# Weighted expert rows added straight to the token rows in memory, in place of an expert buffer that is filled, written and gathered back

## The chip, the cores and the metric

The kernel runs on one NeuronCore of a Trainium2 chip. The metric is the device time of one launch in microseconds (us). The time before is 2746.78 us, the median of three runs (2743.92 to 2747.47).

The core has five engines that run their own instruction streams and meet only at semaphores: TensorE (PE, with PEld for its weight loads), VectorE (DVE), ScalarE (ACT), GpSimd (POOL) and SyncE (SP). SP and POOL issue the transfers; 16 DMA engines carry them out, in two queues here: q1 for what SP issues, q0 for what POOL issues.

## The reference, cut to what matters

Two blocks are computed one after the other on 512 tokens of width 1024. The change touches only the last part of the second one, a mixture of experts: each token chooses 8 of 64 experts, each expert is a small gated network of width 256, and what the chosen experts return is weighted and summed per token.

```python
gw = jnp.take_along_axis(scores, top_e, axis=1)
gw = gw / jnp.sum(gw, axis=-1, keepdims=True) * ROUTED_SCALE
...
def step(y, blk):
    tok, wt, e = blk
    out = swiglu(hf[tok], exp_gate[e], exp_up[e], exp_down[e])
    return y.at[tok].add(out.astype(F32) * wt[:, None]), None
y, _ = lax.scan(step, jnp.zeros((T, D), F32), ...)
shared = swiglu(hf, sh_gate, sh_up, sh_down)
return (y.astype(h.dtype) + shared).reshape(B, S, D)
...
x = x + g2 * moe_ffn(h2, ...)
return rms_norm_2(x, final_g)
```

Everything is in 32-bit floats.

## The kernel before, in words

The program is a list of phases. Each is a block in which every engine has its own instruction list, and all engines meet at a barrier where a block ends. Four phases matter here.

**`phase_recur`** (its first block, lines 1464 to 1609). While the other engines work on the recurrence, SP copies `K.res` 18 times into the memory buffer `expert_out` (lines 1470 to 1472), 2 MB a time, so that every row of it that a later gather could touch holds finite numbers. SP waits for the last copy before it comes to the barrier.

**`phase_route`** chooses the experts and gives each of the 4096 pairs of a token and an expert a slot. Slots come in blocks of 128 rows, and blocks in trips of three: blocks 0 and 1 of a trip belong to one expert each, block 2 is split between two experts, 64 rows each. So a trip uses weights of four experts ("lanes" 0 to 3). PE turns one-hot rows (`within`, and `place`, which carries the token's number) into the list of the token of every slot, by 32 matrix products of 96 columns (line 2000). DVE makes `place` for it (line 2171), and then the weights `K.weight` of the pairs (lines 2176 to 2182).

**`phase_experts`** is a loop of 17 trips, three steps each (`steps`, line 2216; two trips are written out, 15 are a hardware loop). In step `s`:

- PE turns the token rows of the next block (line 2270), multiplies this block by its gate and up weights (line 2292), multiplies the block before by its down weights (line 2283), and turns the hidden rows (line 2299).
- ACT and DVE take the results out of PSUM. `move_out` copies the two halves of a finished block (128 rows of 1024) into one of three places of `out`. It waits until the store that used this place has landed.
- POOL issues, in this order: the gather of the next block's token rows (`gather`, line 2369), the load of gate and up weights (`load`, line 2383, `in_exp_gu`, 2 MB for a lane) as soon as PE has done with them three blocks earlier, and the load of the down weights (`in_exp_down`, 1 MB for a lane) under the same condition. Block 2 has two lanes, so two loads of each. A load whose lane keeps its expert moves nothing, since its row numbers lie out of bounds. POOL runs its list in order, so whatever one instruction waits for, the loads behind it wait for too. The tiny `TENSOR_TENSOR` and `COPY` instructions on one column carry the waits and copy the row numbers.
- SP stores the 128 finished rows, 512 KB, to `expert_out` (line 2408).

**`phase_combine`** gathers, for each of four tiles of 128 tokens, 8 rows per token from `expert_out` (32 gathers of 512 KB by POOL, line 2434). PE adds the shared expert and the first three (lines 2443, 2449), DVE the other five (line 2464, 128x1024 each), all weighted. Then come the gate, the residual, the final norm (lines 2468 to 2476 with ACT's 2485 and 2487) and the stores.

## Time and profile before

| what | value |
|---|---|
| median of the runs | 2746.78 us |
| the profiled execution | 2757.87 us |
| its span, first to last instruction | 2756.1 us |
| mean granted TensorE clock over the span | 0.919 |
| PE busy, of the span | 2372.7 us, 86% |
| POOL busy, of the span | 399.6 us, 14% |
| DMA over the span | 439.96 MB, mean 160 GB/s |
| `phase_experts`, from its first instruction to its last | 2066.6 to 2687.3 us |
| `phase_combine`, to the end of the span | 2687.3 to 2756.1 us |

The profiled execution takes 1.8 us more than its span and is 11.1 us slower than the median of the runs. PE is busy in nearly all of the expert loop, so its average over the whole program says little about any one stage; the rows further down are therefore taken stage by stage. An engine's idle time is named by what ended it: `<-PE psum L2283` means that an instruction waited for line 2283 on PE.

### The profile page before, as it was taken

To read this page: it belongs to the slowest core of one execution; us is meant where nothing else is said; L and a number is where in the kernel's file an instruction comes from. 1 tells how busy PE (TensorE), PEld (TensorE's weight loads), DVE (VectorE), ACT (ScalarE), POOL (GpSimd) and SP (SyncE) were. 2 spreads that over 40 slices of the span, in tenths; PEclk is the share of its full clock that TensorE was granted. 3 is DMA by queue.
4 is the path that set the end of the run, shared out by engine and by line. 5 is a ranking of instruction groups with operands and counts; after the bars stand their busy time and mean duration, and the time that the engine had idled before them with its cause. 6 is when DMAs were issued, how large, how long until landed. Compare 5 with 4: busy or idle time off the path is not lost. (4 is left out here: it accounts for less than half of the span.)

```text
span 2756.1 us, 23237 instructions
## 1 busy us (share of the span) xinstructions
PE 2372.7 (86%) x8683; PEld 1216.6 (44%) x8683; DVE 908.7 (33%) x1540; ACT 491.0 (18%) x879; POOL 399.6 (14%) x776
## 2 busy tenths in 40 slices
PE   6999998999989699961636898898887999999995
PEld 3444644434434244420315888343453444444442
DVE  3448732222210400049873333111381111111116
ACT  1014621111100010011433222010111111111111
POOL 0004003100000000000001000000005444444425
PEclk9999999999999899975768999999898999999997
DMA  8512005454221202120192000221208999999877
GB/s 331 206 39 77 1 1 199 153 180 156 84 107 61 77 33 90 61 69 0 34 416 117 1 1 1 92 92 61 84 1 329 389 422 349 392 372 398 345 286 282
DMA packets 65806, 439.96 MB, mean 160 GB/s; under 512 B 11922, under 2 KB 12578, under 8 KB 40640
## 3 DMA queue, kind: packets, MB, share of 16 engines
q0 software_dynamic: 35744, 252.85, 23.3%
q1 hardware_dynamic: 29984, 186.04, 17.6%
q8 instruction: 53, 0.87, 0.1%
q14 instruction: 25, 0.20, 0.0%
HBM read 412.08 MB, written 71.33 MB: 175 GB/s over the span
## 5 line engine op out<-in xcount | busy, mean ns | idle before, releaser
L2292 PE MATMUL psum<-arena 128*64 128x512 f32 (+1 forms) x1088 | 361.7, 596 | 0.0
L927 PE MATMUL psum<-arena 128*128 128x512 f32 x704 | 305.7, 594 | 2.1 <-PEq L858 2.1
L2292 PEld LDWEIGHTS psum<-arena 128*64 128x64 f32 (+1 forms) x1088 | 139.1, 164 | 186.0 <-issue 186.0
L927 PEld LDWEIGHTS psum<-arena 128*128 128x128 f32 x704 | 132.7, 190 | 175.3 <-issue 175.3
L2283 PE MATMUL psum<-arena 128*64 128x512 f32 (+1 forms) x544 | 186.2, 598 | 1.2 <-ACT arena L2325 1.2
L1814 PE MATMUL psum<-arena 128*128 128x512 f32 x384 | 167.6, 599 | 11.4 <-DMA arena<-in_w_gates 11.4
L1144 PE MATMUL psum<-arena 128*128 128x512 f32 x384 | 166.8, 597 | 1.9 <-ACTq L1187 1.9
L1056 PE MATMUL psum<-arena 128*128 128x512 f32 x352 | 153.3, 599 | 7.0 <-PEq L157 7.0
L986 DVE SCALAR_TENSOR_TENSOR arena<-psum,arena 128x511 f32<-128x511 f32 x88 | 66.0, 750 | 253.3 <-ACT arena L961 251.7
L2353 DVE TENSOR_TENSOR arena<-arena,psum 128x256 f32<-128x256 f32 x51 | 21.5, 421 | 342.2 <-ACT arena L2321 342.2
L1654 PE MATMUL psum<-arena 128*128 128x128 f32 x1024 | 126.2, 285 | 7.8 <-DVE arena L1734 7.8
L1654 PEld LDWEIGHTS psum<-arena 128*128 128x128 f32 x1024 | 122.2, 198 | 11.5 <-DVE arena L1734 8.5
L833 PE MATMUL psum<-arena 128*128 128x512 f32 x256 | 115.8, 616 | 8.8 <-DMA arena<-in_w_out 8.0
L1814 PEld LDWEIGHTS psum<-arena 128*128 128x128 f32 x384 | 73.7, 193 | 104.0 <-issue 92.4
L2283 PEld LDWEIGHTS psum<-arena 128*64 128x64 f32 (+1 forms) x544 | 68.5, 163 | 113.2 <-issue 111.8
L1144 PEld LDWEIGHTS psum<-arena 128*128 128x128 f32 x384 | 73.5, 192 | 94.6 <-issue 92.5
L1056 PEld LDWEIGHTS psum<-arena 128*128 128x128 f32 x352 | 67.6, 192 | 92.8 <-issue 92.8
L393 DVE SCALAR_TENSOR_TENSOR arena<-arena 128x512 f32<-128x512 f32 x120 | 95.1, 836 | 11.4 <-PEq L429 10.1
L833 PEld LDWEIGHTS psum<-arena 128*128 128x128 f32 x256 | 50.5, 198 | 73.6 <-issue 73.6
L2347 DVE COPY arena<-psum 128x512 f32<-128x512 f32 x51 | 35.3, 692 | 139.0 <-PE psum L2283 139.0
L961 ACT ACTIVATE arena<-psum,arena 128x512 f32<-128x512 f32 x44 | 34.2, 777 | 262.6 <-PE psum L927 262.6
L245 PE MATMUL psum<-arena 128*32 128x512 f32 x384 | 56.2, 711 | 25.4 <-DMA arena<-in_w_ada 25.4
(487 smaller groups left out, 2916.5 us busy)
## 6 DMA issues: line engine op xcount, KB each, us to landing
scratch_expert_out<-arena SPq DMA_DIRECT2D x18, 2048.0 KB, 22.9
scratch_expert_out<-arena SPq DMA_DIRECT2D x51, 512.0 KB, 9.5
arena<-in_w_ada SPq DMA_DIRECT2D x12, 2048.0 KB, 14.8
arena<-in_ada_w POOLq DMA_DIRECT2D x12, 2048.0 KB, 8.4
arena<-in_w_up SPq DMA_DIRECT2D x22, 1024.0 KB, 5.0
arena<-in_w_in SPq DMA_DIRECT2D x9, 2048.0 KB, 8.0
arena<-in_w_down SPq DMA_DIRECT2D x5, 2048.0 KB, 7.9
arena<-in_w_gates SPq DMA_DIRECT2D x4, 2048.0 KB, 8.1
```

The lines of the kernel that those rows point to most:

```text
L245: last = pe.matmul(bank[32 * j:32 * j + 32, :], vec[:, k, :], w[:, 512 * k:512 * k + 512], start=(r == 0), stop=(r == 1))
L393: K.tap.by(dve.scalar_tensor_tensor(out=conv[:, k, :], in0=x, scalar=w, in1=conv[:, k, :], op0=ALU.mult, op1=ALU.add))
L833: last = pe.matmul(K.bank[2 * t + half], lhs[:, k, P * t:P * t + P], slots[k // per][:, k % per, 512 * half:512 * half + 512], start=(k == ...
L927: last = pe.matmul(K.bank[2 * (n % 3) + half], w[:, k, P * half:P * half + P], K.h[:, k, :], start=(k == 0), stop=(k == KD - 1))
L986: link(dve, dve.scalar_tensor_tensor(out=c[:, to], in0=u[:, fr], scalar=taps[:, n, 4 * half + tap:4 * half + tap + 1], in1=c[:, to], op0=A ...
L1056: last = pe.matmul(K.bank[2 * t + half], K.hmid[:, k, P * t:P * t + P], w[:, k % per, 512 * half:512 * half + 512], start=(k == 0), stop=( ...
L1144: last = pe.matmul(K.bank[4 * s + b], w[:, k, P * b:P * b + P], K.h[:, k, :], start=(k == 0), stop=(k == KD - 1))
L1654: last = pe.matmul(out, a, inv[right][:, g, C * h:C * h + C], start=True, stop=True)
L1814: last = pe.matmul(K.bank[n % 8], w[:, k, at:at + P], src[:, k, :], start=(k == 0), stop=(k == inner - 1))
L2283: last = pe.matmul(K.bank[5 + half][r, :], ht[:, b, P * k + r.start:P * k + r.stop], down[:, lane, D * k + 512 * half:D * k + 512 * half + ...
L2292: last = pe.matmul(K.bank[2 + s][r, :], xt[:, s, P * k + r.start:P * k + r.stop], gu[:, lane, 2 * E_FF * k:2 * E_FF * (k + 1)], start=(k = ...
L2347: dve.tensor_copy(out[:, (s - 1) % U, 512:D], K.bank[6]).then_inc(out_dve.sem, 1)
```

## The change

The buffer `expert_out` is gone. In its place is `moe`, 512 rows of 1024, one for each token.

- `phase_recur` no longer fills anything.
- `phase_route` computes `K.weight` ahead of `place`, and `place` gets a second part that carries the weights; the 32 products for the list have 192 columns in place of 96. Out of them come `K.row_weight` (the weight of every slot), `K.home` and `K.home2` (the token row of every slot, with rows 64 to 127 of a split block moved out of bounds in `home`, and rows 0 to 63 in `home2`).
- `phase_experts`: SP stores the shared expert's 512 rows to `moe` first, and POOL waits for that ahead of its first trip. ACT and DVE multiply by the slot's weight as they copy out of PSUM. POOL then adds the block's rows to `moe` by an indirect transfer that accumulates. Blocks 0 and 1 take one such transfer, block 2 takes two, as its halves can hold the same token. Each add waits until the one before it has landed, since two of them can touch the same row.
- `phase_combine` loads the four tiles of `moe` and goes on to the gate, the residual and the norm.

What the new functions do in order is best seen in POOL's list. Engine POOL, the hardware loop, step 0, from the load of gate and up weights to that of the down weights; before:

```order
L2383 DMA arena<-in_exp_gu,arena 128x4096
L2374 TENSOR_TENSOR arena<-arena 128x1
L2377 COPY arena<-arena 128x1
L2380 TENSOR_TENSOR arena<-arena 128x1
L2383 DMA arena<-in_exp_down,arena 128x2048
```

The same place in the changed kernel (`scratch_moe` is `moe` in memory, `arena` is everything in SBUF):

```order
L2412 DMA arena<-in_exp_gu,arena 128x4096
L2241 REGISTER_ALU
L2417 TENSOR_TENSOR arena<-arena 128x1
L2419 TENSOR_TENSOR arena<-arena 128x1
L2264 ISA
L2421 TENSOR_TENSOR arena<-arena 128x1
L2422 ISA
L2422 COPY arena<-arena 128x1
L2428 REGISTER_ALU
L2429 TENSOR_TENSOR arena<-arena 128x1
L2430 DMA scratch_moe<-arena 512x1024
L2403 TENSOR_TENSOR arena<-arena 128x1
```

Once a trip, the second add of the split block of two trips ago now stands between the two loads of step 0. L2417, L2419 and L2421 wait in turn for ACT's half, for DVE's half and for the add before it.

Engine POOL, the end of a step, from the load of the down weights to the gather of the next step; before:

```order
L2383 DMA arena<-in_exp_down,arena 128x2048
L2366 ISA
L2366 COPY arena<-arena 128x1
L2234 REGISTER_ALU
L2368 TENSOR_TENSOR arena<-arena 128x1
L2369 DMA arena<-scratch_h,arena 128x1024
```

And in the changed kernel:

```order
L2412 DMA arena<-in_exp_down,arena 128x2048
L2417 TENSOR_TENSOR arena<-arena 128x1
L2419 TENSOR_TENSOR arena<-arena 128x1
L2271 ISA
L2421 TENSOR_TENSOR arena<-arena 128x1
L2422 ISA
L2422 COPY arena<-arena 128x1
L2429 TENSOR_TENSOR arena<-arena 128x1
L2430 DMA scratch_moe<-arena 512x1024
L2395 ISA
L2395 COPY arena<-arena 128x1
```

Every step now ends with an add, of the block of the same number one trip ago, ahead of the next gather and the next loads.

Engine DVE, the end of `phase_route`; before, the weights come last:

```order
L2168 TENSOR_TENSOR arena<-arena 128x1024
L2171 TENSOR_SCALAR arena<-arena 128x96 x8
L2180 TENSOR_TENSOR arena<-arena 128x512
L2181 TENSOR_TENSOR arena<-arena 128x512
L2182 TENSOR_REDUCE arena<-arena 128x8
```

And in the changed kernel, the same work for one tile of tokens:

```order
L2161 TENSOR_TENSOR arena<-arena 128x512
L2162 TENSOR_TENSOR arena<-arena 128x512
L2163 TENSOR_REDUCE arena<-arena 128x8
L2166 TENSOR_SCALAR arena<-arena 128x32
L2167 TENSOR_SCALAR arena<-arena 128x32
L2168 CAST arena<-arena 128x64
L2172 TENSOR_TENSOR arena<-arena 128x1024
L2175 TENSOR_SCALAR arena<-arena 128x96
L2176 TENSOR_SCALAR arena<-arena 128x96
```

The weights (4 times L2161 to L2163) moved ahead of `place`, and `place` has two instructions for each pair in place of one.

The diff, cut to its core:

```diff
@@ phase_recur
-            for n in [LANE * lane + t for lane in range(UNROLL) for t in range(8, LANE, NT)]:
-                filled.by(sp.dma_start(d["expert_out"][n:n + NT].rearrange("b p n -> p b n"), K.res[:, :, :]), 16)
-            sp.wait_ge(filled.sem, filled.n)
@@ phase_route
+                    r_step.by(ts(place[:, t, j, 0, :], count[:, 0:BLOCKS], part[:, 1, n:n + 1], const[:, RC_TOKEN + t:RC_TOKEN + t + 1], ALU.is_equal, ALU.mult))
+                    last = ts(place[:, t, j, 1, :], count[:, 0:BLOCKS], part[:, 1, n:n + 1], K.weight[:, t, j:j + 1], ALU.is_equal, ALU.mult)
...
+            step(dve.tensor_copy(K.row_weight[:, 0:BLOCKS], K.bank[4][:, BLOCKS:2 * BLOCKS]))
+            shared_slots = K.bank[4][:, 2 * LANE:3 * LANE]
+            step(ts(num[:, 20:21], const[:, RC_ROW:RC_ROW + 1], 63.5, NOWHERE, ALU.is_gt, ALU.mult))
+            step(ts(num[:, 21:22], const[:, RC_ROW:RC_ROW + 1], 63.5, NOWHERE, ALU.is_lt, ALU.mult))
+            step(ts(K.home[:, 0:2 * LANE], K.bank[4][:, 0:2 * LANE], 2.0 * T, None, ALU.add))
+            step(ts(K.home[:, 2 * LANE:3 * LANE], shared_slots, 2.0 * T, num[:, 20:21], ALU.add, ALU.add))
+            step(ts(K.home2[:, 2:2 + LANE], shared_slots, 2.0 * T, num[:, 21:22], ALU.add, ALU.add))
@@ phase_experts
             def move_out(i, s):
                 blocks_done(act, down_mm, i, s, -1)
-                landed(act, out_dma, i, s, -1 - U)
-                act.activation(out[:, (s - 1) % U, 0:512], K.bank[5], ACT.Copy).then_inc(out_act.sem, 1)
+                slot_added(act, i, s)
+                act.activation(out[:, (s - 1) % U, 0:512], K.bank[5], ACT.Copy, scale=K.row_weight[:, at(i, s - 1)]).then_inc(out_act.sem, 1)
...
-                dve.tensor_copy(out[:, (s - 1) % U, 512:D], K.bank[6]).then_inc(out_dve.sem, 1)
+                dve.tensor_scalar(out[:, (s - 1) % U, 512:D], K.bank[6], K.row_weight[:, at(i, s - 1)], None, ALU.mult).then_inc(out_dve.sem, 1)
...
+            def add(i, s, off, before, column, ready, index):
+                blocks_done(pool, out_act, i, s, off)
+                pool.tensor_tensor(wait_for[:, 8:9], K.rstd[:, 0:1], K.rstd[:, 0:1], ALU.add)
+                blocks_done(pool, out_dve, i, s, off)
+                pool.tensor_tensor(wait_for[:, 9:10], K.rstd[:, 0:1], K.rstd[:, 0:1], ALU.add)
+                before()
+                pool.tensor_tensor(wait_for[:, 10:11], K.rstd[:, 0:1], K.rstd[:, 0:1], ALU.add)
+                pool.tensor_copy(homes[:, column:column + 1], index).then_inc(ready.sem, 1)
...
+                pool.tensor_tensor(wait_for[:, 11:12], K.rstd[:, 0:1], K.rstd[:, 0:1], ALU.add)
+                pool.indirect_dma_start(d["moe"], bass.IndirectOffsetOnAxis(ap=homes[:, column:column + 1], axis=0), out[:, (s + off) % U, :], None,
+                                        bounds_check=T - 1, oob_is_err=False, compute_op=ALU.add).then_inc((added if column < U else added2).sem, 16)
+
+            def add_first(i, s, off):
+                n = off // U
+                before = (lambda: rows_added(pool, i, U * n + s)) if s else (lambda: second_added(pool, i, n))
+                add(i, s, off, before, s, home_ready, K.home[:, at(i, s + off)])
...
             def weights(i, s):
                 load(i, s, gu_mm, gu, gu_rows, 0, gu_ready, gu_in)
+                if s == 0 and (not isinstance(i, int) or i >= 2):
+                    add_second(i, -2 * U)
                 load(i, s, down_mm, down, down_rows, LANES, down_ready, down_in)
...
+                if not isinstance(i, int) or i >= 1:
+                    add_first(i, s, -U)
+
+            def rest(n):
+                add_second(n, -U)
+                for s in range(U):
+                    add_first(n, s, 0)
+                add_second(n, 0)
+
+            pool.wait_ge(shared_out.sem, 16)
+            steps(pool, step, rest)
...
-                dst = d["expert_out"][at(i, s)].rearrange("a p n -> (a p) n")
-                sp.dma_start(dst, out[:, s, :]).then_inc(out_dma[s].sem, 16)
+            shared_out.by(sp.dma_start(d["moe"].rearrange("(t p) n -> p t n", p=P), K.shared[:, :, :]), 16)
@@ phase_combine
-                sem_in[n % RING].by(pool.indirect_dma_start(yg[:, n % RING, :], None, d["expert_out"].rearrange("b p n -> (b p) n"),
...
-                    add = dve.scalar_tensor_tensor(out=s, in0=yg[:, n % RING, :], scalar=K.weight[:, t, j:j + 1], in1=banks(t) if j == ON_PE else s,
...
+                dve.wait_ge(moe_in[t].sem, 16)
+                dve.wait_ge(row_in.sem, 16)
+                link(dve, dve.tensor_tensor(gated[:, :], moe[:, t, :], K.arow[:, 3, :], ALU.mult), K.dve_step)
...
+                moe_in[t].by(sp.dma_start(moe[:, t, :], d["moe"][P * t:P * t + P, :]), 16)
```

## Rows read from the trace of the kernel before

**Rows 1.** Waits in the loop, 2120 to 2680: us in total, times, longest.
```profile
PE psum L2283 <- ACT arena L2325: 1.2, 1, 1.2
...
POOL arena L2374 <- PE psum L2283: 201.6, 47, 5.4
```

**Rows 2.** Windows of one trip: length; PE, PEld, DVE, ACT, POOL; PEclk, DMA share, GB/s.
```profile
2134.60:2169.20 34.60, 34.60 (x127) 15.35 (x126) 5.28 (x9) 5.52 (x12) 15.44 (x38) 1.00 1.01 421
...
2584.40:2619.00 34.60, 34.60 (x128) 15.40 (x126) 5.41 (x9) 5.56 (x12) 15.67 (x37) 1.00 1.01 421
```

**Rows 3.** Timeline of POOL, 2306 to 2315: start, duration, instruction [idle before it].
```profile
2306.83 0.19 POOL L2374 TENSOR_TENSOR arena<-arena 128x1 f32<-128x1 f32 x1 [3.85 <-PE psum L2283]
...
2308.06 1.03 POOL L2383 DMA_INDIRECT arena<-in_exp_down,arena  x1 [0.53 <-issue]
...
2310.39 0.19 POOL L2366 COPY arena<-arena 128x1 uint32 x1
...
2312.43 0.21 POOL L2374 TENSOR_TENSOR arena<-arena 128x1 f32<-128x1 f32 x1
...
2313.56 1.02 POOL L2383 DMA_INDIRECT arena<-in_exp_gu,arena  x1 [0.53 <-issue]
```

**Rows 4.** Timelines of POOL and of PE at the start of the loop.
```profile
2070.36 1.09 POOL L2369 DMA_INDIRECT arena<-scratch_h,arena  x1 [0.61 <-issue]
...
2072.65 1.05 POOL L2383 DMA_INDIRECT arena<-in_exp_gu,arena  x1 [0.57 <-issue]
...
2076.89 1.03 POOL L2369 DMA_INDIRECT arena<-scratch_h,arena  x1 [0.53 <-issue]
...
2074.50 1.97 PE L2270 MATMUL psum<-arena 128*128 128x128 f32 x8 [10.21 <-DMA arena<-scratch_h,arena]
2085.81 1.97 PE L2270 MATMUL psum<-arena 128*128 128x128 f32 x8 [9.34 <-DMA arena<-scratch_h,arena]
```

**Rows 5.** Tile `in_exp_gu`, 2100 to 2680: from issue to landing.
```profile
DMA to landing us min/median/max: 13.3/14.3/17.0
```

**Rows 6.** DMA queues, 2066 to 2690: packets, MB, share of 16 engines.
```profile
q0 software_dynamic: 27072, 199.26, 79.3%
q1 hardware_dynamic: 7460, 27.20, 10.8%
```

**Rows 7.** The fill (tile `scratch_expert_out`), and the timeline where its block ends.
```profile
DMA to landing us min/median/max: 10.8/22.9/26.7
...
1463.99 0.60 ACT L1519 ACTIVATE arena<-psum 128x512 f32<-128x512 f32 x1 [8.48 <-DVE arena L1567]
...
1467.66 2.79 PE L1623 MATMUL psum<-arena 128*128 128x128 f32 x12 [6.19 <-PEq L1464]
```

**Rows 8.** Timelines of PE and of DVE at the end of the routing.
```profile
2043.20 13.97 PE L1994 MATMUL psum<-arena 128*128 128x512 f32 x32 [1.46 <-DVE arena L2159]
2057.01 7.28 PE L2000 MATMUL psum<-arena 128*128 128x96 f32 x64
...
2055.01 2.01 DVE L2171 TENSOR_SCALAR arena<-arena 128x96 f32<-128x96 f32 x8
2057.13 0.69 DVE L2180 TENSOR_TENSOR arena<-arena 128x512 f32<-128x512 f32 x1
...
2065.81 0.26 DVE L2184 TENSOR_SCALAR arena<-psum 128x96 uint32<-128x96 f32 x1
```

**Rows 9.** Timelines of SP, ACT and DVE, end of the loop and last phase.
```profile
2684.39 0.33 SPq L2408 DMA_DIRECT2D scratch_expert_out<-arena  x1
...
2687.05 0.20 ACT L2332 ACTIVATE arena<-arena 128x1 f32<-128x1 f32 x1 [2.82 <-DMA scratch_expert_out<-arena]
...
2722.24 1.22 DVE L2468 TENSOR_TENSOR arena<-arena 128x1024 f32<-128x1024 f32 x1
...
2727.91 1.27 DVE L2464 SCALAR_TENSOR_TENSOR arena<-arena,psum 128x1024 f32<-128x1024 f32 x1
...
2751.75 1.28 DVE L2476 SCALAR_TENSOR_TENSOR arena<-arena 128x1024 f32<-128x1024 f32 x1
```

More of the change, by code:

```diff
@@ L1999, in _ @@
                 for j in range(TOP):
-                    last = pe.matmul(K.bank[4][:, 0:BLOCKS], within[:, t, j, :], place[:, t, j, :], start=(t + j == 0), stop=(t == NT - 1 and j == TOP - 1))
+                    last = pe.matmul(K.bank[4][:, 0:2 * BLOCKS], within[:, t, j, :], place[:, t, j, :, :].rearrange("p v n -> p (v n)"), start=(t + j == 0), stop=(t == NT - 1 and j == TOP - 1))
             list_mm.by(last)
@@ L2159, in _ @@
                 sh_mul.by(tt(act_h[:, m, :], hg[:, m, :], K.bank[6 + m], ALU.mult))
+            for t in range(NT):
+                a = tmp[:, t, :].unsqueeze(1).to_broadcast([P, TOP, EXPERTS])
+                b = slot_f[:, t, :].unsqueeze(2).to_broadcast([P, TOP, EXPERTS])
+                step(tt(eq[:, :, :], a, b, ALU.is_equal))
+                step(tt(eq[:, :, :], eq[:, :, :], sc[:, t, :].unsqueeze(1).to_broadcast([P, TOP, EXPERTS]), ALU.mult))
+                step(dve.tensor_reduce(K.weight[:, t, :], eq[:, :, :], AX.X, ALU.add))
             dve.wait_ge(slots_done.sem, 1)
@@ L2252, in wait_lane, with rows_added, second_added, slot_added @@
             engine.wait_ge(signal.sem, i * 16 + 16 * (at // U + 1))
+    def rows_added(engine, i, count):
+        if not isinstance(i, int):
+            engine.wait_ge(added.sem, i * (16 * U) + 16 * count)
+        elif U * i + count > 0:
+            engine.wait_ge(added.sem, 16 * (U * i + count))
+    def second_added(engine, i, count):
+        if not isinstance(i, int):
+            engine.wait_ge(added2.sem, i * 16 + 16 * count)
+        elif i + count > 0:
+            engine.wait_ge(added2.sem, 16 * (i + count))
+    def slot_added(engine, i, s):
+        if s % U == 0:
+            second_added(engine, i, s // U - 1)
+        else:
+            rows_added(engine, i, s - U)
     def at(i, n):
@@ L2328, in rest @@
                 move_out(n, U)
-                for s in range(U):
-                    act.wait_ge(out_dma[s].sem, n * 16 + 16)
-                    act.activation(g[:, 0, s:s + 1], K.rstd[:, 0:1], ACT.Copy)
+                rows_added(act, n, U)
+                act.activation(g[:, 0, 0:1], K.rstd[:, 0:1], ACT.Copy)
+                second_added(act, n, 1)
+                act.activation(g[:, 0, 1:2], K.rstd[:, 0:1], ACT.Copy)
             move_x(0, 0, 0)
@@ L2418, in phase_combine @@
[L2418 removed]
+    moe, out, gated = sb("c_moe", [P, NT, D]), sb("c_out", [P, NT, D]), sb("c_gated", [P, D])
     frow = sb("final_row", [P, D])
[L2420 to L2422 removed]
@@ L2453, in _ @@
+    moe_in = [sig(f"c_landed{t}") for t in range(NT)]
+    row_in, x3, squared, ms, root, done, stored = (sig(n) for n in ("final_landed", "x3", "x3_squared", "x3_ms", "x3_root", "out_ready", "out_stored"))
+    with nc.Block() as block:
         @block.vector
@@ L2479, in _ @@
         def _(act):
-            for t in range(NT):
-                for j in range(ON_PE):
-                    diag_in.by(act.activation(diag[:, t, j, :], K.ident[:, :], ACT.Copy, scale=K.weight[:, t, j:j + 1]))
             for t in range(NT):
@@ L2490, in _ @@
         def _(sp):
-            row_in.by(sp.dma_start(frow[:, :], d["rows"][ROWS.index("final_g_2")].partition_broadcast(P)), 16)
+            for t in range(NT):
+                moe_in[t].by(sp.dma_start(moe[:, t, :], d["moe"][P * t:P * t + P, :]), 16)
+                if t == 0:
+                    row_in.by(sp.dma_start(frow[:, :], d["rows"][ROWS.index("final_g_2")].partition_broadcast(P)), 16)
             for t in range(NT):
```

84 lines of the change are left out of this document (21 added, 63 removed).

## The prediction

> **What bounds the kernel now.** Five views, in this order. The waits inside the expert loop come first: in 560 us PE waited once, for 1.2 us, while POOL waited 201.6 us in 47 pieces, always for PE's down products [rows 1]. So the loop goes at PE's pace and POOL has spare time. The windows of one trip say the same: 34.6 us a trip, PE busy in all of it, at the full clock of 2.4 GHz. They also show what is nearly as tight: in full trips the DMA engines are busy all the time and move 421 GB/s [rows 2]. Of the 16 whole trips cut this way, seven read a share of 1.01 (the first and the last of them stand there), the other nine less, since in those a lane keeps its expert and its loads move nothing. Third, POOL's own timeline: what each issue costs it [rows 3]. Fourth, how far a transfer is behind its issue: a load of gate and up weights lands 13.3 to 17.0 us after it was issued [rows 5], although its 2.1 MB take 5.0 us at 421 GB/s. The rest is queue. Last, the last phase, where DVE works through four tiles one after the other [rows 9].
>
> **How the queue behaves** decides this case. At the start of the loop the gather issued at 2070.36 finds nothing ahead, and PE has its rows at 2074.50, 4.1 us later. The gather issued at 2076.89 stands behind one load of 2.1 MB and one of 1.05 MB, and PE gets its rows at 2085.81, 8.9 us later [rows 4]. So POOL's transfers are served in the order of issue, and one that others wait for pays for all ahead of it. The Trainium skill says so too (DMA: Bandwidth & Descriptors, "Queues, rings and completion order": each DMA engine consumes its ring in order, and the increment of the semaphore lands only after every earlier write of that engine); by that rule the two gathers should differ as they do.
>
> **The change, part by part.**
>
> *Fill, gone.* ACT ends the block's work at 1464.6, the next block starts at 1467.7 [rows 7]. SP's wait for the last copy fills those 3.1 us, of which a barrier needs some. Between 0 and -3.1, taken as -2.5 us.
>
> *Routing.* Before, PE was busy with the shared expert until 2057.01, so the making of `place` (last piece 2055.01 to 2057.02) was hidden, and the weights ran beside the list products, 2057.13 to 2065.8 [rows 8]. Now the weights (8.7 us) and 32 more instructions (2.01/8 = 0.25 each, 8.0) stand ahead of the last `place`: 2057.0 + 16.7 = 2073.7. Then PE has one tile of lists left, 8 products. One of 96 columns took 7.28/32 = 0.23 us, one of 512 took 13.97/16 = 0.87 (each is two entries of the row), so 192 columns lie near 0.38: 3.0 us. Then DVE's last instruction of 0.26 and six more like it, 1.7 with the hand-over. End 2078.6 in place of 2066.1: +12.5 us (10 to 14).
>
> *Start of the loop.* POOL now waits ahead of its first loads for SP's 2 MB store. The nearest row is a fill copy of 2 MB: 10.8 us at the least [rows 7]. From 2066.4 that is 2077.2, where POOL's first gather was issued by 2071.45 [rows 4]. I take +5 us (0 to 6).
>
> *The loop, POOL's time.* A gather costs POOL 2.04 us from its copy to the next instruction, a one-lane load 2.15 (2312.43 to 2314.58), a two-lane load 3.56 (2306.83 to 2310.39) [rows 3]. An add is a gather's list with three more small instructions of about 0.2: 2.6 us. Four in a trip: 10.4. Its idle time is 201.6/47 = 4.3 a step, 12.9 a trip [rows 1]. So the issues alone fit, with 2.5 us a trip to spare, and anything POOL waits beyond that makes the trip longer, since nothing in its list can pass.
>
> *The loop, the waits.* Each add waits for the one before. With a step's gather and load between them there is time. But around the split block two adds follow closely: first half, gather, load, second half, load, first add of the next trip. I follow one full trip, with t = 0 at the first issue of the two-lane gate and up load. From [rows 4], a quiet transfer starts about 2 us after its issue starts and lands about 0.9 after its last byte (4.1 less 1.25 for 0.52 MB). Transfers at 421 GB/s: 5.0 us for a lane's gate and up weights, 2.5 for down, 1.25 for 128 rows. An accumulating row has to be read as well as written, and no row here shows one; I take twice the price, 1.25 for a half block, 2.5 for a full one.
> - Queue: two-lane loads, 2.0 to 16.9. POOL has issued them by 5.9 and the half-block add by 8.5; it runs 16.9 to 18.2 and lands at 19.1.
> - POOL has issued gather and load of step 0 by 12.7 and then waits for that landing: 6.4 us.
> - The second half's add goes out at 20.3 (small instructions and the gap before an issue: 1.2), behind the gather (to 19.4) and load (to 24.4): lands at 26.5. POOL has issued the down load by 23.5 and waits again, 3 us.
> - First add of the next block: issued 27.7, quiet queue, starts 29.7, ends 32.2, lands 33.0. Then gather, load, load, add, gather by 39.6, with no wait. The next trip's loads go out at 40.8; the queue is 1.8 us behind.
>
> Period 42.6 us in place of 34.6, if the margins of start and landing are as in the quiet case. Half those margins, which a busy queue hides in part, gives 40. I take 41.3: +6.7 for a full trip. PE is not late in this by its own work: it has 34.6 of 41.3. Where a lane is kept, 7.5 us of queue fall away: in the two-lane part the first wait goes, +1.6 remain; in step 0 or 1, 5 to 6. About +2.9 on average, a choice. 7 x 6.7 + 8 x 2.9 = 70 us over the 15 trips in the hardware loop. PE will have gaps of a few us, in which its clock may fall to 1.2 GHz (the span's mean of 0.919 of full speed shows that it does elsewhere); I count nothing, since PE isn't on the path, up to +20.
>
> The 51 stores of 512 KB that go took 10.8% of 624 us, 67 us of queue for 27.2 MB [rows 6]. The 4096 added rows are 16.8 MB: 42 us at the plain price, 83 at twice. So the total load hardly changes; its order does. ACT's and DVE's products with a weight take what their copies took, and both are busy in 5.3 and 5.5 us of a trip's 34.6 [rows 2]: 0.
>
> *End of the loop.* The last store took 2.7 us (2684.39 to 2687.05) [rows 9]. Now two adds in series, each 1.2 to 1.6 of POOL and at least 4.1 for the transfer, 11 us: +8 (5 to 14).
>
> *Last phase.* Of 68.8 us (2687.3 to 2756.1), what stays is a load of 0.5 to 1 MB, 4.7 us; four times gate to norm, 5.7 each (2722.24 to 2727.91 [rows 9]) and 1.3 for a table load of ACT, 24.0; and from the last DVE instruction's end, 2753.0, to the end, 3.1. Together 31.8: -37.0 us (-33 to -39).
>
> **Sum.** Outside the loop -2.5 + 12.5 + 5 + 8 - 37 = -14. With the loop +70: +56. On the profiled execution of 2757.9 that is 2814; the median of the runs is 11.1 lower: 2803 us.
>
> **Rivals.**
> 1. *The adds stay hidden: faster.* Place: the two waits of POOL around the split block. If an add lands within 5.2 us of its issue (the half block's: 1.0 + 2.04 + 2.15) and within 3.2 (the second's), POOL's extra wait stays under 2.5 us a trip and the loop keeps 34.6. That is the point from which it decides. For it: a quiet gather took 4.1 us. Against: rows 5 and the second gather of rows 4. It would need the queue to serve a late small transfer early. The time: 2803 - 70 = 2733. The Trainium skill has a price that speaks for it (DMA: Bandwidth & Descriptors, "Anatomy of one DMA": about 2.0 us plus the bytes over 436 GB/s, 3.2 for 512 KB); by that alone every add would land in time, but the measured gather of the same size took 4.1 quiet and 8.9 in the queue.
> 2. *An accumulating row costs much more than two plain ones: slower still.* At four times the plain price, the half-block adds take 1.25 more each, the full ones 2.5 each, all on the path I followed: +7.5 a trip, +112. At three times half of that, 2803 + 56 = 2859, which I take for this case. For it: nothing in the trace bounds it from above. Against: total queue time would still fit.
>
> **Chances.** Mine 0.52, its own range 2765 to 2845. Rival 1 0.20, rival 2 0.20, something between mine and rival 1 (one of the two waits hidden) 0.08. A run of three tells some 0.2%, 5.5 us, from no change. Faster 0.22, same 0.05, slower 0.73. The range for 8 in 10, 2738 to 2885, cuts off most of rival 1 and the far end of rival 2.
>
> **What would show it.** Right: POOL waits for landings of `scratch_moe` at the second add and at the first add of the next trip, trips of 40 us and more, PE waiting for `in_exp_gu`, and a DMA share under 0.95 in the windows of full trips. The last phase 32 us, the routing's end 12 us later. Wrong: PE still without gaps from 2120 on (rival 1), or adds that land more than 8 us after their issue with nothing ahead of them (rival 2). If the trips are 34.6 us long, my picture of the queue is wrong.

## The result and the profile after

| | before | after |
|---|---|---|
| median of the runs, us | 2747.12 (2743.92 to 2759.10, 4 runs) | 2874.58 (2873.24 to 2876.80, 4 runs) |
| ratio, 95% interval | | 1.0456 [1.0424, 1.0488] |
| the profiled execution, us | 2757.87 | 2874.98 |
| its span, us | 2756.1 | 2873.2 |
| mean granted TensorE clock over the span | 0.919 | 0.910 |
| POOL busy, of the span | 399.6 us, 14% | 532.1 us, 19% |

The changed kernel is 127 us slower, where 56 were forecast. Cut at the places at which the prediction cut, the two profiled executions differ by this:

| stage | before, us | after, us | difference | forecast |
|---|---|---|---|---|
| block of the recurrence (the fill) | 1369.7 to 1467.6 | 1359.2 to 1453.4 | -3.7 | -2.5 |
| from there to the start of `phase_experts` | to 2066.6 | to 2065.5 | +13.1 | +12.5 |
| to the first gate and up product | 21.0 | 24.2 | +3.2 | +5 |
| to the 51st (50 steps of the loop) | 580.0 | 709.4 | +129.4 | +70 |
| from there to the last phase's first load | 19.9 | 41.7 | +21.7 | +8 |
| last phase | 68.6 | 32.4 | -36.2 | -37 |
| sum | | | +127.5 | +56 |

The execution of before was 10.5 us behind the other one already when the first of these stages began (1369.7 against 1359.2). So the two spans differ by only 117.1 us, while the sum of the stages, 127.5, is near the difference of the medians. Four of the six rows came out within 2 us. The misses are the loop, by 59 us, and what follows it, by 14.

Waits of the changed kernel in the loop, 2150 to 2800: us in total, times, longest.

```profile
POOL arena L2421 <- DMA scratch_moe<-arena: 131.7, 29, 9.8
...
PE psum L2320 <- DMA arena<-in_exp_gu,arena: 92.3, 25, 9.1
POOL arena L2412 <- issue: 60.0, 119, 1.7
```

The row of [rows 1] in which POOL waited 201.6 us for PE is gone. POOL waits for the landings of its own adds, and PE, which had no gap, waits 92.3 us for weights that POOL issues late.

Windows of single trips, from the first gate and up product of one to that of the next, in the order length; PE, PEld, DVE, ACT, POOL; PEclk, DMA share, GB/s. Here are three trips of the kernel before, the 5th, the 7th and the 10th, and the sum over all 16:

```profile
2226.41:2261.24 34.83, 34.83 (x129) 15.47 (x128) 5.42 (x9) 5.56 (x12) 15.68 (x37) 1.00 1.01 423
...
2296.07:2330.94 34.87, 34.87 (x129) 15.51 (x127) 5.41 (x9) 5.56 (x12) 15.67 (x37) 1.00 0.83 309
...
2400.60:2435.43 34.83, 34.83 (x129) 15.47 (x128) 5.41 (x9) 5.56 (x12) 15.67 (x37) 1.00 0.76 284
...
sum 556.83, PE 555.90 PEld 247.22 DVE 85.93 ACT 88.43 POOL 247.57; mean PE 34.74 PEld 15.45 DVE 5.37 ACT 5.53 POOL 15.47
```

The same three trips of the changed kernel:

```profile
2250.98:2293.22 42.24, 36.76 (x129) 15.83 (x128) 5.59 (x10) 5.77 (x13) 24.42 (x60) 0.96 0.94 337
...
2337.62:2381.68 44.06, 36.78 (x129) 15.91 (x128) 5.60 (x10) 5.77 (x13) 25.11 (x58) 0.92 0.65 208
...
2469.34:2511.29 41.95, 36.88 (x129) 15.91 (x128) 5.59 (x10) 5.77 (x13) 26.29 (x64) 0.92 0.64 208
...
sum 677.61, PE 590.94 PEld 256.14 DVE 88.68 ACT 91.61 POOL 393.08; mean PE 36.93 PEld 16.01 DVE 5.54 ACT 5.73 POOL 24.57
```

This is the reading that the prediction had wrong. In the 5th trip the engines of the DMA had no gap before (share 1.01); in the 7th and the 10th lanes keep their experts and the queue has much less to do. All three are about equally long now. The four trips that read 1.01 before take 42.8 us on average (42.24, 44.40, 40.70, 43.94), near the 42.6 that the prediction worked out with quiet margins. But the trips in which the queue is busy for 0.64 or 0.65 of the time take the same.

The packets of the DMA trace tell which loads moved their weights. In all 17 split blocks both lanes were loaded (256 packets of 16 KB for gate and up, 256 of 8 KB for down, each time); every kept lane is that of block 0 or block 1. Measured in the hardware loop from the first load of one split block to that of the next, the 7 trips that load all lanes take 42.9 us on average, and the 8 with one or two kept lanes 44.0.

POOL's timeline in the 7th trip: start, duration, instruction, and in brackets the idle time before it.

```profile
2353.19 1.04 POOL L2412 DMA_INDIRECT arena<-in_exp_gu,arena  x1 [0.54 <-issue]
2354.54 0.99 POOL L2412 DMA_INDIRECT arena<-in_exp_gu,arena  x1 [0.30 <-issue]
...
2356.79 1.03 POOL L2412 DMA_INDIRECT arena<-in_exp_down,arena  x1 [0.53 <-issue]
2358.13 0.99 POOL L2412 DMA_INDIRECT arena<-in_exp_down,arena  x1 [0.30 <-issue]
...
2360.55 1.62 POOL L2430 DMA_INDIRECT scratch_moe<-arena  x1 [0.54 <-issue]
...
2365.38 1.04 POOL L2412 DMA_INDIRECT arena<-in_exp_gu,arena  x1 [0.54 <-issue]
...
2374.12 0.19 POOL L2421 TENSOR_TENSOR arena<-arena 128x1 f32<-128x1 f32 x1 [7.34 <-DMA scratch_moe<-arena]
...
2381.76 0.19 POOL L2421 TENSOR_TENSOR arena<-arena 128x1 f32<-128x1 f32 x1 [2.32 <-DMA scratch_moe<-arena]
```

The first half's add is issued at 2360.55 and the next add may go on at 2374.12, 13.6 us later, because the four loads of the split block lie ahead of it. The lanes kept in this trip, one of block 1 and one of block 0, are none of those: the four move their full 6.3 MB, 15 us at 421 GB/s. The Trainium skill has the rule (DMA: Bandwidth & Descriptors, "Queues, rings and completion order": each engine goes through its ring in order), and this row agrees: the quickest add of the loop landed 3.0 us after its issue, this one 13.6. Tile `scratch_moe` of the changed kernel, 2150 to 2650:

```profile
L2430 POOL DMA_INDIRECT scratch_moe<-arena x47: 1590/1611/1625, 2155.1 to 2644.7; - x47
...
DMA to landing us min/median/max: 3.0/6.4/15.1
```

What one add costs POOL, from its timeline around 2405:

```profile
2404.39 0.21 POOL L2417 TENSOR_TENSOR arena<-arena 128x1 f32<-128x1 f32 x1
...
2405.81 1.61 POOL L2430 DMA_INDIRECT scratch_moe<-arena  x1 [0.55 <-issue]
2406.89 0.73 POOL L2395 COPY arena<-arena 128x1 uint32 x1
2407.71 0.19 POOL L2397 TENSOR_TENSOR arena<-arena 128x1 f32<-128x1 f32 x1
```

The issue takes 1.61 us where a plain one takes 1.03 [rows 3], and the copy behind it can't end before that. From 2404.39 to the end of the issue, 2407.42, it is 3.0 us. Four of them are 12.1 of the 12.9 us a trip that POOL had to spare [rows 1].

End of the loop, timeline of POOL's waiting instructions and issues, then ACT and SP:

```profile
2804.46 0.20 POOL L2421 TENSOR_TENSOR arena<-arena 128x1 f32<-128x1 f32 x1 [10.52 <-DMA scratch_moe<-arena]
...
2805.58 1.57 POOL L2430 DMA_INDIRECT scratch_moe<-arena  x1 [0.53 <-issue]
...
2812.71 1.59 POOL L2430 DMA_INDIRECT scratch_moe<-arena  x1 [0.50 <-issue]
...
2818.56 1.57 POOL L2430 DMA_INDIRECT scratch_moe<-arena  x1 [0.50 <-issue]
...
2826.03 1.56 POOL L2430 DMA_INDIRECT scratch_moe<-arena  x1 [0.50 <-issue]
...
2832.11 1.56 POOL L2430 DMA_INDIRECT scratch_moe<-arena  x1 [0.53 <-issue]
...
2838.13 0.20 ACT L2361 ACTIVATE arena<-arena 128x1 f32<-128x1 f32 x1 [7.11 <-DMA scratch_moe<-arena]
...
2840.76 0.33 SPq L2511 DMA_DIRECT2D arena<-scratch_moe  x1
```

Five adds stand there in series, each 5.9 to 7.5 us behind the one before. The prediction counted two. The adds lag a whole trip behind the products, so `rest` has the second half of the last trip but one and all four of the last trip to do.

### The profile page after: what moved, and what is told of

It is laid out like the page before. It is cut to its first block and busy times, and to the rows that moved or that the text cites. A ratio compares the mean times of both kernels' runs of the same rounds, so it can differ in the third digit from the quotient of the medians.

```text
span 2873.2 us, 23497 instructions
## 1 busy us (share of the span) xinstructions
PE 2360.3 (82%) x8619; PEld 1208.7 (42%) x8619; DVE 893.6 (31%) x1558; ACT 491.2 (17%) x866; POOL 532.1 (19%) x1152
## 5 line engine op out<-in xcount | busy, mean ns | idle before, releaser
L2320 PE MATMUL psum<-arena 128*64 128x512 f32 (+1 forms) x1088 | 396.0, 653 | 92.3 <-DMA arena<-in_exp_gu,arena 92.3
L2320 PEld LDWEIGHTS psum<-arena 128*64 128x64 f32 (+1 forms) x1088 | 148.3, 178 | 305.8 <-issue 207.4
L927 PEld LDWEIGHTS psum<-arena 128*128 128x128 f32 x704 | 132.7, 190 | 174.5 <-issue 174.5
L2311 PE MATMUL psum<-arena 128*64 128x512 f32 (+1 forms) x544 | 186.2, 598 | 1.4 <-ACT arena L2353 1.4
L1650 PEld LDWEIGHTS psum<-arena 128*128 128x128 f32 x1024 | 120.6, 196 | 11.5 <-DVE arena L1730 8.5
L1810 PEld LDWEIGHTS psum<-arena 128*128 128x128 f32 x384 | 73.7, 193 | 104.2 <-issue 92.5
L2430 POOL DMA_INDIRECT scratch_moe<-arena x68 | 109.4, 1608 | 38.8 <-issue 37.7
L2311 PEld LDWEIGHTS psum<-arena 128*64 128x64 f32 (+1 forms) x544 | 68.5, 163 | 113.4 <-issue 111.8
L1144 PEld LDWEIGHTS psum<-arena 128*128 128x128 f32 x384 | 73.5, 192 | 94.7 <-issue 92.3
L1056 PEld LDWEIGHTS psum<-arena 128*128 128x128 f32 x352 | 67.4, 192 | 92.5 <-issue 92.5
L2349 ACT ACTIVATE arena<-psum 128x256 f32<-128x256 f32 x51 | 19.6, 383 | 454.0 <-PE psum L2320 454.0
L2376 DVE TENSOR_SCALAR arena<-psum,arena 128x512 f32<-128x512 f32 x51 | 38.3, 751 | 147.3 <-PE psum L2311 147.3
```

Source lines behind the costliest of these rows:

```text
L927: last = pe.matmul(K.bank[2 * (n % 3) + half], w[:, k, P * half:P * half + P], K.h[:, k, :], start=(k == 0), stop=(k == KD - 1))
L1056: last = pe.matmul(K.bank[2 * t + half], K.hmid[:, k, P * t:P * t + P], w[:, k % per, 512 * half:512 * half + 512], start=(k == 0), stop=( ...
L1144: last = pe.matmul(K.bank[4 * s + b], w[:, k, P * b:P * b + P], K.h[:, k, :], start=(k == 0), stop=(k == KD - 1))
L1650: last = pe.matmul(out, a, inv[right][:, g, C * h:C * h + C], start=True, stop=True)
L1810: last = pe.matmul(K.bank[n % 8], w[:, k, at:at + P], src[:, k, :], start=(k == 0), stop=(k == inner - 1))
L2311: last = pe.matmul(K.bank[5 + half][r, :], ht[:, b, P * k + r.start:P * k + r.stop], down[:, lane, D * k + 512 * half:D * k + 512 * half + ...
```

## The experiments

The kernel before ran beside each group: medians 2748.65 us (first four), 2746.02 (next four), 2744.03 (last three). The loop is read in each trace as above, from the first gate and up product to the 51st; the tail from there to the last phase's first load.

| kernel | median, us | ratio to before, 95% | loop, us | tail, us |
|---|---|---|---|---|
| before | 2747.12 | | 580.0 | 19.9 |
| changed | 2874.58 | 1.0456 [1.0424, 1.0488] | 709.4 | 41.7 |
| no adds | 2723.65 | 0.9914 [0.9889, 0.9939] | 579.3 | 17.1 |
| plain rows | 2813.71 | 1.0240 [1.0186, 1.0294] | 660.4 | 30.1 |
| empty adds | 2828.64 | 1.0294 [1.0245, 1.0343] | 676.0 | 29.4 |
| four buffers | 2777.02 | 1.0106 [1.0056, 1.0156] | 606.0 | 30.0 |
| four buffers, plain rows | 2750.85 | 1.0019 [1.0008, 1.0030] | 579.7 | 26.8 |
| four buffers, empty adds | 2753.85 | 1.0027 [1.0013, 1.0041] | 581.0 | 26.6 |
| second buffer | 2796.91 | 1.0193 [1.0175, 1.0210] | 630.2 | 33.0 |
| early adds | 2833.63 | 1.0320 [1.0303, 1.0338] | 671.1 | 37.1 |
| second buffer, early adds | 2785.69 | 1.0156 [1.0136, 1.0177] | 621.5 | 32.5 |
| changed, lean adds | 2862.73 | 1.0438 [1.0409, 1.0468] | 702.5 | 40.9 |
| all four edits | 2782.50 | 1.0145 [1.0125, 1.0166] | 618.7 | 31.5 |

**No adds.** All waits and issues of adds go.

```diff
     def rows_added(engine, i, count):
+        return
...
     def second_added(engine, i, count):
+        return
...
             def add(i, s, off, before, column, ready, index):
+                return
```

> The changed kernel without its adds: POOL issues none of the 68 accumulating transfers and nobody waits for one, so the routed experts are missing from the output. It gives the floor of the loop. Every theory: trips of 34.8 us as before the change, and the last phase begins some 20 us sooner after the last product. About 2874.6 - 129 - 20 = 2725 us. If the trips stay above 36 us, something other than the adds lengthens them (the weighted copies out of PSUM, the order of the loads).

2723.65. The loop is that of before, 579.3 us. So the whole loss of the loop belongs to the adds and their waits, and nothing to the scaling by ACT and DVE. It also bounds what the change could give with its routing as it is: 0.9%.

**Plain rows.** The same transfers, waits and rows, written instead of accumulated.

```diff
-   bounds_check=T - 1, oob_is_err=False, compute_op=ALU.add)
+   bounds_check=T - 1, oob_is_err=False)
```

> The changed kernel with plain scattered rows in place of accumulating ones, all instructions and waits kept (the output holds one expert's rows, not the sum). Theory of the waits (POOL waits for landings that stand behind the queued loads): an add's own bytes are half as long in the queue, some 3 us a trip less, 2874.6 - 40 = 2835 us, and POOL still waits 6 us or more a trip for landings. Rival, traffic (the doubled cost of an accumulating row fills the DMA engines): 4096 rows at half the price, and the loop falls back to near 35 us a trip, 2760 us or less.

2813.71: between the two, with 80 of the 129 us of loop loss left. Accumulating costs 49 us of loop here, but waits and issues cost more. The time lies between the 2835 of the theory of the waits and the rival's 2760. What an accumulating row costs where POOL waits for it shows best at the add of block 0, which has the least ahead of it: from issue to landing it takes 6.2 us in the changed kernel and 3.4 with plain rows (medians of the 15 trips of the hardware loop).

**Empty adds.** Each destination row lies past the buffer, so nothing is written.

```diff
-step(ts(K.home[:, 0:2 * LANE], K.bank[4][:, 0:2 * LANE], 2.0 * T, None, ALU.add))
+step(ts(K.home[:, 0:2 * LANE], K.bank[4][:, 0:2 * LANE], 8.0 * T, None, ALU.add))
```

(and so in the two lines behind it)

> The changed kernel with all rows of every add out of bounds: the transfers are issued and waited for, but move no row (the routed experts are missing from the output). Theory of the waits: a landing still stands behind the loads ahead of it, so POOL still waits; 4 us a trip less for the rows' own time, trips near 39 us, about 2874.6 - 65 = 2810 us. Rival, traffic: with no bytes the trips are 34.8 us and the time is near 2735 us. Rival, POOL's own time for the adds (3.1 us each, 12.4 of the 12.9 us it had to spare): little changes, trips stay over 42 us.

2828.64. The theory of traffic alone is out: with no byte of the adds to move, 96 of the 129 us remain. The theory of the waits gave 2810, and the rival of POOL's own time wanted trips over 42 us; they are 40.6, so neither holds alone. The kernel is even 15 us slower than plain rows with their data (two runs of each, whose ranges lie apart). Tile `scratch_moe`, 2150 to 2650, of the plain rows:

```profile
L2430 POOL DMA_INDIRECT scratch_moe<-arena x50: 1019/1030/1034, 2154.0 to 2648.1; - x50
...
DMA to landing us min/median/max: 2.1/4.8/14.8
```

and of the empty adds (min/median/max ns of an issue, then us from issue to landing):

```profile
L2430 POOL DMA_INDIRECT scratch_moe<-arena x48: 1590/1612/1625, 2153.2 to 2638.1; - x48
...
  POOL arena L2421: 83.3, 19
...
DMA to landing us min/median/max: 2.7/4.9/5.4
```

An accumulating issue takes 1.61 us of POOL even where it moves nothing, against 1.03. The landings in these two views can't be set side by side: those of the plain rows are of all adds, but of the empty ones the trace has only the second halves'. For the 12 second halves alone the medians are 4.9 us empty, 4.4 plain and 5.1 accumulating. For a first half's empty add, behind the four loads of the split block, POOL's timeline tells it:

```profile
2391.71 1.61 POOL L2430 DMA_INDIRECT scratch_moe<-arena  x1 [0.55 <-issue]
...
2404.29 0.19 POOL L2421 TENSOR_TENSOR arena<-arena 128x1 f32<-128x1 f32 x1 [6.37 <-DMA scratch_moe<-arena]
```

POOL goes on 12.6 us after the issue, although the add moves nothing: it pays for what is ahead of it in the queue. The Trainium skill says what such a window is (Perfetto Trace Analysis, "Per-instruction lifecycle: what the profiler-reported window actually captures": a transfer that GpSimd issues ends in the profile when its descriptors are made, not when the bytes have moved). The two 1.61 rows agree. Why the descriptors of an accumulating transfer take longer, no run here shows.

**Four buffers.** The adds of each of the four kinds (steps 0, 1, first half, second half) go to a buffer of their own, so none waits for another; ACT and DVE still wait for the landing of the add that used their place of `out`. The last phase reads one buffer only, so three adds in four are missing from the output. SP stores 8 MB at the start in place of 2, which costs 14 us (first gate and up product at 2103.6 in place of 2089.7).

```diff
     def rows_added(engine, i, count):
+        return
...
     def second_added(engine, i, count):
+        return
...
-                slot_added(act, i, s)
+                landed(act, added, i, s, -1 - U)
...
-                pool.indirect_dma_start(d["moe"], ...
+                pool.indirect_dma_start(d["moe" + ["", "1", "2", "3"][column]], ...
```

> The changed kernel with four buffers in memory for the four adds of a trip, so that no add waits for another one (only the reuse of a place in SBUF, a trip later, is waited for). All 68 accumulating transfers, their bytes and POOL's instructions stay; the last phase reads one buffer, so the output lacks three adds in four, and the first store is four times as long (about +12 us at the start). Theory of the waits: POOL waits for no landing, its list of 34 us a trip just fits, trips 35 to 37 us, about 2765 us. Rival, traffic, and rival, POOL's own time: trips stay at 42 us or more, about 2880 us.

2777.02, where the theory of the waits gave 2765 and its rivals 2880: 98 us back although each row is still accumulated and each issue still made. Queue of POOL's transfers, 2150 to 2650 (packets, MB, share), and PE's wait there:

```profile
q0 software_dynamic: 29441, 173.07, 94.3%
...
PE psum L2323 <- DMA arena<-in_exp_gu,arena: 19.3, 9, 4.0
```

POOL waits for no landing any more. What is left, 26 us of loop, is PE waiting for weights behind a queue that is busy 94% of the time, against 84.4% in the changed kernel.

**Four buffers with plain rows, and with empty adds.** The edits of the second and the third experiment on top of the fourth.

> The kernel with four buffers and no wait between transfers (2777 us), with its rows written plainly instead of accumulated; the sums in memory are not formed. If what is left of the loop's loss there (trips of 36.6 us on average in place of 34.8) is the double traffic of accumulating rows in a queue that is busy 94% of the time, the trips go back to 34.8: 2746 us. If it is POOL's time for the issues, 1.61 us against 1.03 for a plain one, they go back too, so this run together with the one that has empty transfers tells the two apart. If neither, it stays at 2777.

> The same four-buffer kernel, accumulating, but every destination row number lies past the buffer, so that all transfers are issued and move no row. Traffic theory: nothing to move, trips of 34.8, 2743 us. POOL-time theory: the issues still take 1.61 us each, so it stays near 2777. Beside the kernel with the waits and empty transfers (2829) it gives the price of the waits alone, 85 us by the first theory and 52 by the second.

2750.85 and 2753.85, loops of 579.7 and 581.0: no loss in either. So those 26 us are the traffic of accumulating rows. It isn't POOL's time, since the empty adds have issues of 1.61 us as well; and POOL's time alone, 12.1 of 12.9 us, is hidden as long as POOL never waits. The same queue row of the two:

```profile
q0 software_dynamic: 30541, 181.95, 91.5%
```

```profile
q0 software_dynamic: 30526, 167.76, 85.6%
```

An estimate from these rows: the plain adds (57 in this stretch) take 91.5 - 85.6 = 5.9% of 500 us, 0.52 us each. In the run that accumulates, what isn't adds takes about 85.6 x 581/606 = 82.1%, and the 55 adds 12.2%, 1.1 us each. Twice the plain price, as the prediction had assumed; so its second rival is out.

With waits and without, the three kinds of rows now make a table of the loop's loss over 580.0: accumulated 129.4 and 26.0, plain 80.4 and -0.3, empty 96.0 and 1.0. The waits cost 80 to 103 us whatever moves. The empty adds, with their longer issues, lose 16 us of loop more than the plain rows where there are waits, and 1.3 where there are none.

**Second buffer.** Only the second halves of the split blocks go to another buffer, zero at first, which the last phase adds in.

```diff
-pool.indirect_dma_start(d["moe"], ...
+pool.indirect_dma_start(d["moe" if column < U else "moe2"], ...
-before = (lambda: rows_added(pool, i, U * n + s)) if s else (lambda: second_added(pool, i, n))
+before = lambda: rows_added(pool, i, U * n + s)
-add(i, U - 1, off, lambda: rows_added(pool, i, U * n + U), U, ...
+add(i, U - 1, off, lambda: None, U, ...
```

> The changed kernel with one edit: the second halves of the split blocks are added to a token buffer of their own, zero at first, which the last phase adds to the first. So no add waits for one that was issued just before it around the split block, and every other wait has 9 us or more of POOL's own work before it. Theory (the waits of POOL for the landing of neighbouring adds make the trips 43 us long): trips near the 36.6 us of the kernel without waits, loop about 90 us shorter, tail 12 shorter (three adds in series in place of five), start and last phase 12 longer: 2785 us. Rival (the wait only moves to the next first add, since a transfer queued behind loads lands 15 us after its issue whatever it waits for): 2850.

2796.91, where 2785 was expected: 78 us faster than the changed kernel. The rival (the wait only moves) is out; a part of it holds. Waits in the loop, 2150 to 2650:

```profile
POOL arena L2427 <- DMA scratch_moe<-arena: 46.1, 24, 4.4
```

The first add of a trip still waits for the first half's, which stands behind the split block's four loads, and the second for the first.

**Early adds.** Each step's add is issued between the two loads, and the second half's ahead of both.

```diff
-                load(i, s, gu_mm, gu, gu_rows, 0, gu_ready, gu_in)
                 if s == 0 and (not isinstance(i, int) or i >= 2):
                     add_second(i, -2 * U)
+                load(i, s, gu_mm, gu, gu_rows, 0, gu_ready, gu_in)
+                if not isinstance(i, int) or i >= 1:
+                    add_first(i, s, -U)
                 load(i, s, down_mm, ...
```

> The changed kernel with each step's add issued between the gate and up load and the down load instead of behind both, and the second half's add ahead of the gate and up load. Followed by the same sum as in the prediction, the waits around the split block become 2.5 and 4.3 us in place of 6.3 and 2.5: 1 to 2 us less a trip at most: 2850 to 2875 us. If the queue ahead of an add were all that counts, the first half's add would have 5 us less before it, and the time would fall by 5 us a full trip to about 2830.

2833.63, where the sum carried over from the prediction gave 2850 to 2875 and its rival 2830. The rival has the time: the first half's add now lands 15.5 us after the first load of the split block in place of 21.0 (medians), 5.5 earlier, about what the two down loads take. But the gain isn't where the rival put it, 5 us in a full trip: the loop is 38 us shorter, 2.4 us in each of 16 trips, as other waits grow.

```profile
POOL arena L2421 <- DMA scratch_moe<-arena: 72.4, 29, 6.8
```

**Both.** Second buffer and early adds together.

> The second buffer (2797 us alone) and the earlier place of the adds (2834 alone) together. With the second buffer POOL still waited 46 us in 24 pieces in 500 us, mostly for the first half's add that lies behind four loads of the split block; ahead of the two down loads that add lands 5 us earlier, and most of this wait goes. Theory (waits left: under 15 us): 2765 to 2780, near the 2777 of the kernel without any wait. Rival (the two edits take away the same wait): 2795.

2785.69, between the 2765 to 2780 expected and the rival's 2795. The two overlap: 78 and 41 us alone, 89 together. In 2150 to 2650:

```profile
ACT arena L2346 <- DMA scratch_moe<-arena: 36.7, 11, 3.4
...
POOL arena L2427 <- DMA scratch_moe<-arena: 21.3, 11, 4.1
```

POOL's wait is down to 21.3, and a new one stands beside it: ACT waits for the landing of an add before it may write the `out` slot again. There are three slots.

**Lean adds.** Three of the four small instructions ahead of an issue go from the changed kernel; the waits stay.

```diff
                 blocks_done(pool, out_act, i, s, off)
-                pool.tensor_tensor(wait_for[:, 8:9], K.rstd[:, 0:1], K.rstd[:, 0:1], ALU.add)
                 blocks_done(pool, out_dve, i, s, off)
-                pool.tensor_tensor(wait_for[:, 9:10], ...
                 before()
-                pool.tensor_tensor(wait_for[:, 10:11], ...
```

> The changed kernel without the three small instructions of POOL that carried an add's waits (0.13 to 0.15 us each, 68 adds): the waits stay, in a row ahead of the copy of the row numbers. If each of POOL's microseconds in an add is on the path of the loop, 3 x 0.14 x 68 = 29 us go: 2846. Theory: around the split block they are hidden, since POOL waits there for a landing at a fixed time, so only two adds in a trip give back: about 15 us: 2860. If POOL's time were not on the path, 2875.

2862.73, near the 2860 expected. The interval of the ratio overlaps with that of the changed kernel, so a gain isn't told apart from none; the loop of the profiled execution is 7 us shorter. 29 us, the price if each of POOL's microseconds counted, are excluded.

**All four edits.** Second buffer, early and lean adds, and POOL's wait for the shared rows put just ahead of the first add.

> Second buffer, earlier adds, lean adds, and POOL's wait for the store of the shared rows moved from the start of its list to the first add. From 2777 expected for the first two: POOL's time is no more the bound, so lean adds give under 8 us, the start 3. 2760 to 2775. That is still above the kernel before (2746), by the routing (+13), the traffic of accumulating rows (26 us, measured by the four-buffer pair) less what the last phase gives; a time under 2746 would say that the loop's traffic can be hidden too.

2782.50, where 2760 to 2775 was expected: not told apart from second buffer and early adds without the other two, and 1.45% above the kernel before. It is the best of the versions that keep the whole computation. Its loop is 38.7 us longer than before, as much as its whole loss. What keeps it above the 606.0 of the four buffers wasn't taken apart.

Leaving out the fill alone, from the kernel before, wasn't tried: that kernel reads the buffer the fill makes.

## Why the prediction was right in direction and wrong in size

*Where POOL waits.* Right, at both places named, and PE waits for `in_exp_gu` as said. Of the four trips whose DMA share was 1.01 before, three fell under 0.95 and the fourth stood at 0.95.

*"Full trip: 41.3."* Mis-sized by 1.5 us, by halving the margins of start and landing; with the quiet margins the same sum gave 42.6, and 42.8 was measured. That the 42.6 came out is in part luck. In the trip that starts at 2222.40 the three landings came 20.0, 26.4 and 33.7 us after the first load, where the sum had 19.1, 26.5 and 33.0. But the next trip's loads went out at 41.9: the sum had 40.8 there, with too short an add, and 1.8 more for a queue that is behind.

*"Where a lane is kept, +2.9 on average, a choice."* This is the step that failed, and the largest: what a kept lane takes off the waits. Leaving out the first two trips, which are written out and have few adds, the other 14 of the 16 take (677.6 - 33.4 - 36.8)/14 = 43.4 us, +8.6, with hardly a difference between full and kept. Eight kept trips at 8.6 in place of 2.9 are 46 us, seven full ones at 8.6 in place of 6.7 another 13: together the 59 us missed. I had read the kept lane as 7.5 us of queue that go from the wait. The average also took in trips in which the split block keeps a lane, at +1.6. No such trip exists in this run, as its packets show; with the 5 to 6 for block 0 or 1 in all eight trips the term would have been some 21 us larger. The rest of the 46 is size: a lane kept in block 0 or 1 leaves the four loads ahead of the first half's add, and that add landed 19.8 to 23.3 us after the first of them in every trip of the hardware loop. The waits don't hang on the adds' own data either: with empty adds they are still 83.3 us in 500, 6.8 in one of their trips of 40.6.

*"An add costs POOL 2.6."* Mis-sized: 3.0, since an accumulating issue takes 1.61 us and I priced it as a gather's 1.03. That left 0.8 us of POOL's spare 12.9 in place of 2.5, so nearly every microsecond of waiting lengthened the trip: POOL waited 131.7 us in 650 for landings, 8.8 in a trip of 43.4, and the trips are 8.6 longer. The four-buffer kernel with empty adds, whose issues take as long, shows that this time by itself costs nothing.

*"An accumulating row, twice the plain price."* Right in size (1.1 against 0.52 us an add by the estimate above). But its place was wrong: I put it on POOL's path only. Without any wait it still takes 26 us, as PE's wait for weights. And on POOL's path a landing is later by more than the row's own time in the queue: 6.2 us in place of 3.4 at block 0's add.

*"End of the loop, two adds in series, +8."* Wrong in count: five in series, +21.7. The order of `rest` says it: the adds lag by a trip.

*Fill, routing, start, last phase.* -3.7, +13.1, +3.2 and -36.2 against -2.5, +12.5, +5 and -37. The last eight list products of 192 columns were priced at 3.0 us and took 2.87 (16 entries of the row), and the sum held to DVE's last instruction:

```profile
2060.24 2.87 PE L1998 MATMUL psum<-arena 128*128 128x192 f32 x16 [0.97 <-DVE arena L2176]
2063.25 0.26 DVE L2183 TENSOR_SCALAR arena<-psum 128x96 uint32<-128x96 f32 x1 [3.06 <-PE psum L1998]
...
2064.76 0.25 DVE L2190 TENSOR_SCALAR arena<-psum,arena 128x32 uint32<-128x32 f32 x1
```

*Clock.* It fell with the gaps (the granted clock was 0.89 to 1.00 of full in the windows of a trip, where before they read 1.00 from the second trip on), and PE's busy time in a trip rose from 34.7 to 36.9 us. I had counted nothing for it. POOL waited for PE in the loop only twice, 1.1 us in all, so no cost shows; no run separates it.

*Rivals.* The first (adds hidden) would have come about with no wait between adds and plain rows, 579.7. The second (accumulating at three times and more) is out, although its time, 2859, lay nearest: the right time for the wrong reason. Its own sign, adds that land over 8 us after their issue with nothing ahead of them, did not show: block 0's took 6.0 to 6.7.

## What to carry to other kernels

When transfers that must wait for each other share a queue with large loads, price each link at issue to landing with all that is ahead of it in the queue, and check it in the light trips as well as in the full ones: here the loads that fell away weren't those ahead of the longest wait. Before an engine takes over new issues, compare its spare time with the issue's own length, since an engine with no spare time turns each wait into a longer trip. Where sums in memory must be kept in order, several buffers buy back most of that (78 us of 127 here with one more), and a place early in the step buys part of it.

## What the runs showed of the hardware that was not expected

- Issuing an accumulating indirect transfer takes POOL 1.61 us, a plain one 1.03, the same with data and without.
- An indirect transfer with all rows out of bounds costs nearly as much as one with data where it is waited for: for the second halves' adds 4.9 us from issue to landing, against 4.4 plain and 5.1 accumulating with data (medians), never under 2.7; behind the four loads of a split block POOL went on 12.6 us after its issue.
- With the waits, empty accumulating transfers made the kernel slower than plain ones that wrote their rows, 2828.64 against 2813.71; without the waits both were as fast as the kernel before to 0.3%.
- An accumulating row took about twice the DMA time of a plain one (estimate above), and block 0's add landed 6.2 us after its issue in place of 3.4. The DMA time was hidden only while the queue had room: the four-buffer loop was 26 us longer with it.
- The small copy behind an accumulating issue took 0.73 us in place of 0.19, as it ended no earlier than the issue.
